# Hybrid DeltaNet and windowed-attention layer on eight cores: where the transposes of the values stand in levels 3 and 5 of the block inverse

## The chip, the cores and the metric

The kernel runs on the eight cores of one Trainium2 chip. The cores share nothing while it runs: each computes the output of 128 latent tokens, and does alone all that those need. The time is device microseconds of the slowest core. Times named "of the trace" are microseconds from the first instruction of core 5, the slowest core of the profiled execution, unless another core is named. PE is TensorE (PEld its weight loads), DVE is VectorE, ACT is ScalarE, POOL is GpSimd and SP the engine that issues most DMAs.

## What is computed

One layer of a diffusion backbone: a token mixer of two branches (a gated DeltaNet in both directions, and windowed attention), then a convolutional feed-forward network. The change lies in the DeltaNet branch. For each of 8 heads it computes, in chunks (64 tokens in the reference, 128 in the kernel):

```
a_mat = where(strict, beta * (k k^T) * decay, 0)          # strictly lower, one per chunk
rhs   = concat(v * beta, k * beta * exp(gc))
sol   = triangular_solve(I + a_mat, rhs)                  # "unit_diagonal=True"
...
def step(s, xs):                                          # scan over the chunks
    v_new = u_i - w_i @ s
    o_i   = qg_i @ s + qk_i @ v_new
    s     = s * g_last + kd_i^T @ v_new
```

with q, k and v each passed through a centred convolution of 5 taps and SiLU first. The kernel does not solve for a right-hand side: it computes the inverse of (I + a_mat) for all chunks, and multiplies.

## The kernel before

**Stages.** `start_stage` (norms, modulation), `own_stage` (attention, gates, q; PE begins it at 102.9 us), `delta_net` (the DeltaNet; its first weights are fetched at 319.9 us) and `late_stage` (projections and the feed-forward network; it begins at about 1035 us). Every engine has its own list of instructions, written by hand in program order; semaphores join them, and an instruction that waits holds back all that stand behind it on its engine.

**A head.** `delta_net` runs 8 heads one after the other. PE's list for a head is `pe_prepare` (k k^T, keys transposed, q k), `pe_inverse` (the inverse) and `pe_chain` (the scan over the chunks). A head works on 11 chunks and, by direction, on 15 units, of which 13 are inverted by levels.

**The inverse.** Seven levels (`lv` 0 to 6, block sizes 1 to 64) refine the inverse x and its transpose y, all 13 units at once, in two groups q = 0 (7 units) and q = 1 (6 units), each with a bank of PSUM. A level is a ring through three engines:

1. `p` on PE (L1251): 13 small products of b and x.
2. DVE multiplies with the level's mask and writes `p_masked` (L1722), once for each group.
3. `x` on PE (L1263 and L1265): one product with the identity and 7 or 6 small ones for each group.
4. ACT copies the result into `x_half` (L1543), once for each group.
5. `y` on PE (L1278): 13 small products that turn x.
6. ACT copies into `y_half` (L1546), and the next level's `p` needs both.

Between these steps stand fills: `filler` gives PE three or four products (L1164, 440 or 438 columns, float32r) of the projection of the next head's keys and values, in 18 slots, three in each of levels 0 to 5. The last head has no next one and so no fills.

**The values.** DVE convolves the values of the head (L1628, L1631; the last three operations behind its masks of level 2), ACT applies SiLU to all of them in one instruction (L1510, `v_conv`) behind its copies of level 2, with a load of its function table ahead. ACT's copies of level 3 stand behind that SiLU in ACT's list. PE then turns the values chunk by chunk (L1199, `pe_turn_values`): 8 chunks into banks 7 and 6 in level 3, 3 more into bank 7 in level 5. DVE scales the turned values (L1682) behind its masks of level 4 and of level 6; the first reader on PE is `pe_chain`.

Ahead of the turned values PE waits for the SiLU (`silv`), for two copies of level 2 (`qtc`) and for the gate of the head before (`fin`) in level 3, and for the first scaled values (`vhd`) in level 5.

Of the kernel before, what the change touches and what calls it, by code (L numbers as in the profile page):

```python
# [1015 lines left out]
def delta_net(core, d):  # L1016

    nc, vec, mats, split = core.nc, core.vec, core.mats, core.split
    with ExitStack() as st:
# [100 lines left out]
        def halves(t, q, s, odd):  # L1120
            a, b = UG[q]
            return t[:, a:b, :].rearrange("p c (b two s) -> p c b two s", two=2, s=s)[:, :, :, odd, :]

        def packed(b, q, s):
            n = UG[q][1] - UG[q][0]
            return bank[b][:, 0:n * P // 2].rearrange("p (c b s) -> p c b s", c=n, s=s)
# [17 lines left out]
        def pe_proj(pe, h, first, last):  # L1144

            for g, k, v in PM[first:last]:
                tile, (t0, n) = g // 3, GRP[g % 3]
                out = bank[GROUP_BANK[g]][:, 0:n]
                if k == 0 and v == 0:

                    pe.wait_ge(w_split, 2 * h + tile + 1)
                    if g >= 3:
                        pe.wait_ge(evac, h * 6 + 3)
                    if h and g == 0:
                        pe.wait_ge(evac, h * 6)
                        pe.wait_ge(krc, h)
                    if h and g == 1:
                        pe.wait_ge(bqd, h * 4)
                    if h and g == 2:
                        pe.wait_ge(kdd, h * 5)  # L1160
                    if h and g >= 3:
                        pe.wait_ge(ed, h * 4)
                        pe.wait_ge(ea, h * 2)
                mm = pe.matmul(out, (w_lo if v == 2 else w_hi)[tile][:, k, :], (core.h_lo if v == 1 else core.h_hi)[:, k, t0:t0 + n],  # L1164
                               start=(k == 0 and v == 0), stop=(k == KT - 1 and v == 2))
                if k == KT - 1 and v == 2:
                    mm.then_inc(grp, 1)
# [22 lines left out]
        def pe_turn_o(pe, h):  # L1190

            pe.wait_ge(ynd, h + 1)
            pe.transpose(bank[6][:, 0:P], o[:, 0, :], mats[:, C_ID, :])
            pe.matmul(bank[6][:, P:P + 2], o[:, 1, :], mats[:, C_ID, P - 2:P], start=True, stop=True).then_inc(otd, 1)

        def pe_turn_values(pe, h, kb):
            a, b = KB[kb]
            for c in range(a, b):
                mm = pe.transpose(bank[V_BANK[kb]][:, (c - a) * P:(c - a + 1) * P], chunk(v_c, c), mats[:, C_ID, :])  # L1199
            mm.then_inc(vtd, 1)  # L1200
# [24 lines left out]
        def pe_inverse(pe, h):  # L1225
# [9 lines left out]
            def p(n):  # L1235
                lv, q = divmod(n, 2)
                a, b = UG[q]

                pe.wait_ge(bhd, h * 4 + (2, 4)[q])
                if lv:  # L1240

                    pe.wait_ge(yev, h * N + n - 1)
                    x_made(n - 2)
                    pe.wait_ge(pmd, h * N + n - 1)
                if lv == 0:

                    even = core.id_h[:, 0:P:2]
                    pe.matmul(packed(q, q, 1).rearrange("p c b s -> p c (b s)"), id_e[:, :], even.unsqueeze(1).broadcast_to([P, b - a, P // 2]), start=True, stop=False)
                for u in range(a, b):
                    x = half(x_h, u, 1 << lv, 0) if lv else even.unsqueeze(2)  # L1250
                    mm = pe.matmul(packed(q, q, 1 << lv)[:, u - a], b_h[:, u, :], x, start=(lv > 0), stop=(lv > 0 or u == b - 1))  # L1251
                mm.then_inc(pd, 1)

            def x(n):
                lv, q = divmod(n, 2)
                a, b = UG[q]
                pe.wait_ge(pmd, h * N + n + 1)
                pe.wait_ge(yev, h * N + n - 1)
                if lv == 1:
                    pe.wait_ge(kdd, h * 5 + TOK_DONE[q])  # L1260
                if h * M + n - 3 > 0:
                    pe.wait_ge(xev, h * M + n - 3)
                pe.matmul(packed(2 + q, q, 1 << lv), core.id_h[:, :], halves(x_h, q, 1 << lv, 0), start=True, stop=False)  # L1263
                for u in range(a, b):
                    mm = pe.matmul(bank[2 + q][:, (u - a) * P // 2:(u - a + 1) * P // 2], y_h[:, u, :], pm[:, q, u - a, :],  # L1265
                                   start=False, stop=(u == b - 1))
                mm.then_inc(xp, 1)

            def y(n):
                lv, q = divmod(n, 2)  # L1270
                a, b = UG[q]
                x_made(n)
                if h * N + n - 1 > 0:
                    pe.wait_ge(yev, h * N + n - 1)
                pe.wait_ge(unit_y, h + 1)
                turn = core.id_h[:, :].rearrange("p (b two s) -> p b two s", two=2, s=1 << lv)[:, :, 1, :]
                for u in range(a, b):
                    mm = pe.matmul(packed(q, q, 1 << lv)[:, u - a], x_h[:, u, :], turn, start=True, stop=True)  # L1278
                mm.then_inc(yp, 1)

            def filler(slot):
                if h + 1 < HEADS and slot < LEVEL_SLOTS:
                    at = lambda n: PREPARE_PM + n * (HALF_PM - PREPARE_PM) // LEVEL_SLOTS
                    pe_proj(pe, h + 1, at(slot), at(slot + 1))
            for lv in range(LEVELS):
                for q in range(2):
                    p(2 * lv + q)
                filler(3 * lv)
                if lv == 3:

                    pe.wait_ge(silv, h + 1)
                    pe.wait_ge(qtc, h * 2 + 2)
                    if h:
                        pe.wait_ge(fin, h * 2)
                    pe_turn_values(pe, h, 0)
                    pe_turn_values(pe, h, 1)
                if lv == 5:
                    pe.wait_ge(vhd, h * 5 + TOK_DONE[0])
                    pe_turn_values(pe, h, 2)
                if lv:  # L1300
                    for q in range(2):
                        x(2 * lv + q)
                filler(3 * lv + 1)
                for q in range(2):
                    y(2 * lv + q)
                filler(3 * lv + 2)
                if lv == 1 and h:
                    pe.wait_ge(qkm, h + 1)
                    pe_turn_o(pe, h - 1)
                if lv == 2:  # L1310
                    pe.wait_ge(qkm, h + 1)
                    if h + 1 < HEADS:
                        pe.wait_ge(evac, (h + 1) * 6 + 1)
                    for n in range(2):
                        pe.transpose(bank[7][:, n * P:(n + 1) * P], qkd[:, 2 + n, :], mats[:, C_ID, :])
                    pe.wait_ge(bud, h + 1)
                    pe.transpose(bank[7][:, 2 * P:3 * P], ut[:, U_BB, :], mats[:, C_ID, :]).then_inc(qtd, 1)
# [568 lines left out]
        with nc.Block() as block:  # L1886
# [37 lines left out]
            def _(pe):  # L1924
# [26 lines left out]
                for h in range(HEADS):  # L1951
                    pe_prepare(pe, h)
                    pe_inverse(pe, h)
                    pe_chain(pe, h)
# [298 lines left out]
```

## Time and profile before

| | us |
|---|---|
| three runs | 1206.49, 1209.94, 1212.45 |
| median | 1209.94 |
| the profiled execution | 1217.85 |
| its span on the slowest core, core 5 | 1216.1 |
| spans of the eight cores | 1203.5 to 1216.1 |

| engine, core 5 | busy us | share of the span |
|---|---|---|
| PE | 1038.2 | 85% |
| PEld | 894.8 | 74% |
| DVE | 662.1 | 54% |
| ACT | 464.4 | 38% |
| POOL | 195.7 | 16% |

How to read it: the shares are means over stages with different limits, so they don't tell what a change in one head's level 3 is worth. For that one reads which wait ends last in that place, and whether what comes behind it follows at once. The granted clock is the share of 2.4 GHz that TensorE was given: 1.00 is 2.4 GHz, 0.50 is 1.2 GHz, a mean between the two is a stretch with some of each. The ends of matmuls are modelled; their starts are what is read here.

### The profile page before, as it was taken

The numbers are of one execution on the slowest core, as the hardware profiler recorded it, in microseconds if no ns is written. First come the engines' busy times: TensorE is split into PE (matmuls) and PEld (weight loads), VectorE is DVE, ScalarE is ACT, GpSimd is POOL, SyncE is SP. The second block draws the span as 40 slices with busy tenths as digits, with TensorE's granted clock in tenths as the row PEclk, the third lists the DMA queues.
The fourth block names the chain that finished last, engine by engine and source line by source line (L and its number), as shares of the span: only waits on it lengthen the run. The fifth ranks groups of instructions, "written<-read, shape, count | busy, mean of one in ns | idle before, by whom it ended". The sixth has DMA issues, their size and how long they took to land. (4 is left out here: it accounts for less than half of the span.)

```text
span 1216.1 us, 22000 instructions; the slowest of 8 cores (1203.5 to 1216.1 us)
## 1 busy us (share of the span) xinstructions
PE 1038.2 (85%) x8697; PEld 894.8 (74%) x8697; DVE 662.1 (54%) x1515; ACT 464.4 (38%) x1172; POOL 195.7 (16%) x187
## 2 busy tenths in 40 slices
PE   5776899999895798889988988989899677789999
PEld 2434679888684687677777876867778656789998
DVE  0681075443165767666767676666676744146630
ACT  3370122333134545455465455454654553020000
POOL 0360000000233033023221330332121200000000
PEclk9857999999997999998999999989999887798889
DMA  9986781444311011110110110101101000899924
GB/s 279 291 250 175 224 264 54 122 149 147 105 52 40 1 51 40 51 40 2 51 40 2 51 41 21 55 17 51 40 1 34 23 1 1 268 327 308 321 86 146
DMA packets 52697, 128.35 MB, mean 106 GB/s; under 512 B 4452, under 2 KB 31796, under 8 KB 51573
## 3 DMA queue, kind: packets, MB, share of 16 engines
q1 hardware_dynamic: 52597, 126.95, 32.4%
q8 instruction: 71, 1.16, 0.4%
q14 instruction: 29, 0.24, 0.1%
HBM read 126.30 MB, written 0.63 MB: 104 GB/s over the span
## 5 line engine op out<-in xcount | busy, mean ns | idle before, releaser
L1164 PE MATMUL dn_bank<-h_hi,dn_w_lo 128*128 128x440 f32 (+1 forms) x384 | 148.2, 386 | 0.0
L1164 PE MATMUL dn_bank<-h_hi,dn_w_hi 128*128 128x440 f32 (+1 forms) x384 | 146.0, 380 | 0.7 <-ACT conv_in L1493 0.7
L1164 PE MATMUL dn_bank<-h_lo,dn_w_hi 128*128 128x440 f32 (+1 forms) x384 | 143.6, 374 | 0.0
L232 PE MATMUL ps_late<-h,late_w 128*128 128x130 f32 x704 | 90.2, 299 | 4.0 <-DVE h L2128 4.0
L232 PEld LDWEIGHTS ps_late<-h,late_w 128*128 128x128 f32 x704 | 90.1, 214 | 4.2 <-issue 4.2
L232 PE MATMUL ps_own<-h_attention,own_w 128*128 128x130 f32 (+1 forms) x640 | 83.2, 288 | 8.5 <-DMA own_w<-in_w_aq 4.8
L1722 DVE TENSOR_TENSOR p_masked<-dn_bank,constants 128x448 f16<-128x448 f32 x96 | 52.1, 584 | 63.1 <-PE dn_bank L1251 62.4
L232 PEld LDWEIGHTS ps_own<-h_attention,own_w 128*128 128x128 f32 x640 | 79.2, 201 | 9.9 <-issue 8.1
L1861 POOL TENSOR_TENSOR decay_rows<-decay_rows,constants 128x512 f32<-128x512 f32 (+1 forms) x32 | 38.4, 1230 | 285.7 <-DMA decay_rows<-decay_rows_dram 285.7
L1543 ACT ACTIVATE x_half<-dn_bank 128x448 f16<-128x448 f32 x96 | 45.2, 515 | 85.4 <-PE dn_bank L1265 84.8
L1164 PEld LDWEIGHTS dn_bank<-h_hi,dn_w_hi 128*128 128x128 f32 x384 | 73.3, 191 | 3.5 <-issue 1.1
L1164 PEld LDWEIGHTS dn_bank<-h_lo,dn_w_hi 128*128 128x128 f32 x384 | 73.0, 190 | 3.1
L1164 PEld LDWEIGHTS dn_bank<-h_hi,dn_w_lo 128*128 128x128 f32 x384 | 73.0, 190 | 2.8
L1631 DVE SCALAR_TENSOR_TENSOR v_conv<-conv_in,vectors,v_conv 128x436 f32<-128x436 f32 (+2 forms) x96 | 70.5, 734 | 1.9
L1546 ACT ACTIVATE y_half<-dn_bank 128x448 f16<-128x448 f32 x112 | 53.9, 534 | 34.5 <-PE dn_bank L1278 33.5
L1212 PE MATMUL dn_bank<-k_normed 128*128 128x128 f32 x176 | 35.0, 386 | 37.2 <-DVE k_normed L1647 37.2
L1631 DVE SCALAR_TENSOR_TENSOR k_normed<-conv_in,vectors,k_normed 128x436 f32<-128x436 f32 (+2 forms) x96 | 64.6, 673 | 2.9
L1212 PEld LDWEIGHTS dn_bank<-k_normed 128*128 128x128 f32 x176 | 33.1, 292 | 38.7 <-DVE k_normed L1647 28.2
L1695 DVE SCALAR_TENSOR_TENSOR decay_then_b_then_u<-dn_bank,decay_columns,decay_then_b_then_u 128x128 f32<-128x128 f32 x120 | 31.9, 342 | 34.3 <-ACT decay_then_b_then_u L1526 31.3
L1263 PE MATMUL dn_bank<-x_half,identity_half 128*128 128x448 f16 x96 | 36.2, 378 | 13.1 <-DVE p_masked L1722 13.0
L1575 ACT ACTIVATE w_scaled<-dn_bank,decay_columns 128x128 f32<-128x128 f32 x64 | 20.1, 364 | 65.7 <-PE dn_bank L1409 65.6
L232 PE MATMUL ps_late<-ffn_act,down_w 128*128 128x128 f32 x352 | 41.9, 285 | 0.0
(330 smaller groups left out, 2275.8 us busy)
## 6 DMA issues: line engine op xcount, KB each, us to landing
late_w<-in_w_up SPq DMA_DIRECT2D x44, 512.0 KB, 10.1
mix_w_ada<-in_w_ada SPq DMA_DIRECT2D x16, 1024.0 KB, 12.4
down_w<-in_w_down SPq DMA_DIRECT2D x8, 1408.0 KB, 10.4
ffn_w_ada<-in_w_ada SPq DMA_DIRECT2D x8, 1024.0 KB, 9.3
dn_w_raw<-in_w_dn SPq DMA_DIRECT2D x16, 512.0 KB, 4.9
decay_rows<-decay_rows_dram SPq DMA_DIRECT2D x8, 960.0 KB, 4.7
x_line<-in_xT SPq DMA_DIRECT2D x8, 853.0 KB, 16.8
key_rows<-key_rows_dram SPq DMA_DIRECT2D x8, 640.0 KB, 3.2
```

The lines of the kernel that those rows point to most:

```text
L232: mm = pe.matmul(out, w[:, k, :], x(k), start=(k == 0), stop=(k == self.kt - 1))
L1164: mm = pe.matmul(out, (w_lo if v == 2 else w_hi)[tile][:, k, :], (core.h_lo if v == 1 else core.h_hi)[:, k, t0:t0 + n], start=(k == 0 and ...
L1212: mm = pe.matmul(bank[KK_BANK[kb]][:, (c - a) * P:(c - a + 1) * P], chunk(kn, c), chunk(kn, c), start=True, stop=True)
L1263: pe.matmul(packed(2 + q, q, 1 << lv), core.id_h[:, :], halves(x_h, q, 1 << lv, 0), start=True, stop=False)
L1543: act.activation(halves(x_h, q, 1 << lv, 0), packed(2 + q, q, 1 << lv), ACT.Copy).then_inc(xev, 1)
L1546: act.activation(halves(y_h, q, 1 << lv, 1), packed(q, q, 1 << lv), ACT.Copy).then_inc(yev, 1)
L1575: act.activation(wv[:, lane, :], bank[lane][:, P:2 * P], ACT.Copy, scale=col[:, K_KAP, h, u:u + 1]).then_inc(wd, 1)
L1631: ins = dve.scalar_tensor_tensor(out=out[:, a:b], in0=src[:, a + t:b + t], scalar=vec[:, at:at + 1], in1=out[:, a:b], op0=ALU.mult, op1=AL ...
L1695: ins = dve.scalar_tensor_tensor(out=ut[:, u, :], in0=bank[KK_BANK[kb]][:, (c - 4 * kb) * P:(c - 4 * kb + 1) * P], scalar=col[:, K_BSC, h, ...
L1722: dve.tensor_tensor(pm[:, q, 0:k, :].rearrange("p c (b s) -> p c b s", s=1 << lv), packed(q, q, 1 << lv), level_mask(lv, q), ALU.mult).the ...
L1861: pool.tensor_tensor(rows[:, a:b, :], rows[:, a:b, :], mats[:, C_NEG, :].unsqueeze(1).broadcast_to([P, b - a, P]), ALU.add).then_inc(rows_ ...
```

## The change

In `pe_inverse`, two pieces trade places within a level: the two `x` products and the level's second fill come first, and the transposes of the values with their waits follow, directly ahead of `y`. In the levels without transposes the order stays as it was. No instruction is added or taken away, and no other engine's list changes.

```
@@ -1286,6 +1286,10 @@
                 for q in range(2):
                     p(2 * lv + q)
                 filler(3 * lv)
+                if lv:
+                    for q in range(2):
+                        x(2 * lv + q)
+                filler(3 * lv + 1)
                 if lv == 3:
 
                     pe.wait_ge(silv, h + 1)
@@ -1297,10 +1301,6 @@
                 if lv == 5:
                     pe.wait_ge(vhd, h * 5 + TOK_DONE[0])
                     pe_turn_values(pe, h, 2)
-                if lv:
-                    for q in range(2):
-                        x(2 * lv + q)
-                filler(3 * lv + 1)
                 for q in range(2):
                     y(2 * lv + q)
                 filler(3 * lv + 2)
```

PE's list in level 3 of the first head, before: from the end of the first fill (L1164) to `y` (L1278). L1199 are the 8 transposes, L1263 and L1265 the two `x` products.

```order
L1164 MATMUL dn_bank<-h_hi,dn_w_lo 128x440
L1199 MATMUL dn_bank<-constants,v_conv 128x128 x8
L1263 MATMUL dn_bank<-x_half,identity_half 128x448
L1265 MATMUL dn_bank<-p_masked,y_half 128x64 x7
L1263 MATMUL dn_bank<-x_half,identity_half 128x384
L1265 MATMUL dn_bank<-p_masked,y_half 128x64 x6
L1164 MATMUL dn_bank<-h_hi,dn_w_hi 128x440
L1164 MATMUL dn_bank<-h_lo,dn_w_hi 128x440
L1164 MATMUL dn_bank<-h_hi,dn_w_lo 128x440
L1278 MATMUL dn_bank<-identity_half,x_half 128x64 x13
```

The same place with the change:

```order
L1164 MATMUL dn_bank<-h_hi,dn_w_lo 128x440
L1263 MATMUL dn_bank<-x_half,identity_half 128x448
L1265 MATMUL dn_bank<-p_masked,y_half 128x64 x7
L1263 MATMUL dn_bank<-x_half,identity_half 128x384
L1265 MATMUL dn_bank<-p_masked,y_half 128x64 x6
L1164 MATMUL dn_bank<-h_hi,dn_w_hi 128x440
L1164 MATMUL dn_bank<-h_lo,dn_w_hi 128x440
L1164 MATMUL dn_bank<-h_hi,dn_w_lo 128x440
L1199 MATMUL dn_bank<-constants,v_conv 128x128 x8
L1278 MATMUL dn_bank<-identity_half,x_half 128x64 x13
```

The 8 transposes went from ahead of `x` to behind the second fill. Level 5 of the same head, before, on PE:

```order
L1164 MATMUL dn_bank<-h_lo,dn_w_hi 128x438
L1199 MATMUL dn_bank<-constants,v_conv 128x128 x3
L1263 MATMUL dn_bank<-x_half,identity_half 128x448
L1265 MATMUL dn_bank<-p_masked,y_half 128x64 x7
L1263 MATMUL dn_bank<-x_half,identity_half 128x384
L1265 MATMUL dn_bank<-p_masked,y_half 128x64 x6
L1164 MATMUL dn_bank<-h_hi,dn_w_lo 128x438
L1164 MATMUL dn_bank<-h_hi,dn_w_hi 128x438
L1164 MATMUL dn_bank<-h_lo,dn_w_hi 128x438
L1278 MATMUL dn_bank<-identity_half,x_half 128x64 x13
```

And with the change:

```order
L1164 MATMUL dn_bank<-h_lo,dn_w_hi 128x438
L1263 MATMUL dn_bank<-x_half,identity_half 128x448
L1265 MATMUL dn_bank<-p_masked,y_half 128x64 x7
L1263 MATMUL dn_bank<-x_half,identity_half 128x384
L1265 MATMUL dn_bank<-p_masked,y_half 128x64 x6
L1164 MATMUL dn_bank<-h_hi,dn_w_lo 128x438
L1164 MATMUL dn_bank<-h_hi,dn_w_hi 128x438
L1164 MATMUL dn_bank<-h_lo,dn_w_hi 128x438
L1199 MATMUL dn_bank<-constants,v_conv 128x128 x3
L1278 MATMUL dn_bank<-identity_half,x_half 128x64 x13
```

Here the 3 transposes moved in the same way.

## Rows read from the trace of the kernel before

**Rows 1.** PE's waits from 380 to 1010 us: total, times, longest.

```profile
PE dn_bank L1212 <- DVE k_normed L1647: 26.9, 7, 3.8
PE dn_bank L1199 <- ACT v_conv L1510: 18.2, 8, 2.9
```

**Rows 2.** Timeline, level 3 of head 0: start, us, engine, line, [idle before].

```profile
405.66 1.09 DVE L1722 TENSOR_TENSOR p_masked<-dn_bank,constants 128x448 f16<-128x448 f32 x2
...
406.11 0.36 PE L1164 MATMUL dn_bank<-h_hi,dn_w_lo 128*128 128x440 f32 x1
...
407.31 1.30 ACT L1510 ACTIVATE v_conv<-v_conv 128x1314 f32<-128x1314 f32 x1
...
408.67 1.09 PE L1199 MATMUL dn_bank<-constants,v_conv 128*128 128x128 f32 x8 [2.19 <-ACT v_conv L1510]
...
409.60 0.35 PE L1263 MATMUL dn_bank<-x_half,identity_half 128*128 128x448 f16 x1
...
409.99 0.33 PE L1263 MATMUL dn_bank<-x_half,identity_half 128*128 128x384 f16 x1
...
410.19 0.93 ACT L1543 ACTIVATE x_half<-dn_bank 128x448 f16<-128x448 f32 x2 [1.57 <-PE dn_bank L1265]
...
411.01 0.56 PE L1278 MATMUL dn_bank<-identity_half,x_half 128*128 128x64 f16 x13
...
412.28 0.55 PE L1251 MATMUL dn_bank<-x_half,b_half 128*128 128x64 f16 x13
...
412.70 1.09 DVE L1722 TENSOR_TENSOR p_masked<-dn_bank,constants 128x448 f16<-128x448 f32 x2 [4.18 <-PE dn_bank L1251]
```

**Rows 3.** Windows, core 5: from each head's SiLU end to level 4's first `p`.

```profile
core 5: us, PE busy (x) PEld busy (x) DVE busy (x) ACT busy (x) POOL busy (x), PEclk, DMA share, GB/s
408.61:412.28 3.67, 3.61 (x43) 3.00 (x44) 0.00 (x0) 1.78 (x6) 0.00 (x0) 1.00 0.00 0
489.57:494.84 5.27, 5.22 (x44) 4.12 (x44) 0.00 (x0) 1.89 (x5) 0.00 (x0) 0.68 0.00 0
...
981.63:986.12 4.49, 4.10 (x36) 3.28 (x37) 0.00 (x0) 1.60 (x4) 0.00 (x0) 0.62 0.01 4
sum 36.51, PE 35.76 PEld 29.27 DVE 0.00 ACT 14.49 POOL 0.00; mean PE 4.47 PEld 3.66 DVE 0.00 ACT 1.81 POOL 0.00
```

**Rows 4.** Timeline, ACT: the SiLU of the values of heads 1 and 2.

```profile
488.27 1.30 ACT L1510 ACTIVATE v_conv<-v_conv 128x1314 f32<-128x1314 f32 x1
...
570.78 1.30 ACT L1510 ACTIVATE v_conv<-v_conv 128x1314 f32<-128x1314 f32 x1
```

**Rows 5.** Timeline, ACT: SiLU of the keys (three instructions), then a copy.

```profile
442.93 1.47 ACT L1498 ACTIVATE k_normed<-k_normed 128x436 f32<-128x436 f32 x3
444.31 0.51 ACT L1493 ACTIVATE conv_in<-dn_bank 128x440 f32<-128x440 f32 x1
```

**Rows 6.** Windows, core 5: a stretch with 1.00 us of idle PE.

```profile
452.50:461.00 8.50, 7.50 (x52) 7.12 (x52) 5.89 (x15) 3.41 (x11) 0.27 (x1) 1.00 0.23 80
```

**Rows 7.** Timeline, level 5 of head 0.

```profile
416.56 1.09 DVE L1722 TENSOR_TENSOR p_masked<-dn_bank,constants 128x448 f16<-128x448 f32 x2
...
417.02 0.36 PE L1164 MATMUL dn_bank<-h_lo,dn_w_hi 128*128 128x438 f32 x1
...
417.21 0.49 PE L1199 MATMUL dn_bank<-constants,v_conv 128*128 128x128 f32 x3
...
417.54 0.35 PE L1263 MATMUL dn_bank<-x_half,identity_half 128*128 128x448 f16 x1
...
417.93 0.33 PE L1263 MATMUL dn_bank<-x_half,identity_half 128*128 128x384 f16 x1
```

**Rows 8.** Spans of the two slowest cores, with their mean granted clocks.

```profile
core 5: 1216.1 us, clock 0.919
core 6: 1215.3 us, clock 0.914
```

**Rows 9.** Windows, core 6: the sum of its eight stretches as in rows 3.

```profile
sum 34.94, PE 34.20 PEld 27.96 DVE 0.00 ACT 14.53 POOL 0.00; mean PE 4.28 PEld 3.50 DVE 0.00 ACT 1.82 POOL 0.00
```

More of the change, by code:

```diff
@@ L1288, in pe_inverse @@
                 filler(3 * lv)
+                if lv:
+                    for q in range(2):
+                        x(2 * lv + q)
+                filler(3 * lv + 1)
                 if lv == 3:
@@ L1299, in pe_inverse @@
                     pe_turn_values(pe, h, 2)
[L1300 to L1303, printed above, removed]
                 for q in range(2):
```

## The prediction, made before the changed kernel had run

> **What bounds the kernel now.** I read three views in this order. The page's shares come first and settle nothing here: PE is busy 85% of the span, but that is a mean over stages. PE's waits within the DeltaNet stage [rows 1] show where PE is made to stand: 26.9 us, seven times, for the normalized keys at the start of a head, which this change doesn't touch, and 18.2 us, eight times, ahead of the transposes L1199 until ACT has made the SiLU of the values. That second wait, 2.3 us a head, is the place of the change. The timeline of level 3 in head 0 [rows 2] shows what ends last there. The last product of the first fill starts at 406.11 and ends at 406.47. PE then stands for 2.19 us until the SiLU ends at 408.61, and starts the transposes at 408.67. DVE had finished both masked products by 406.75 (405.66 + 1.09), so the x products lacked nothing but their place in the list: they start at 409.60, behind the transposes.
>
> Does a microsecond saved here reach the end? Two things say yes. Behind the wait the ring runs in step with PE: DVE stands idle for 4.18 us ahead of its mask of level 4 [rows 2] and starts it 0.42 us after PE's p (412.28 to 412.70). And the trace holds a natural trial. From the end of the SiLU to the first p of level 4 head 0 takes 3.67 us at a granted clock of 1.00, and head 1 takes 5.27 us at a mean clock of 0.68 [rows 3], 1.60 us more. From SiLU to SiLU the head that begins with the first takes 488.27 - 407.31 = 80.96 us, the one that begins with the second 570.78 - 488.27 = 82.51 us [rows 2, 4], 1.55 us more. What level 3 loses the whole head loses, nearly to the full; so what it gains should be kept as well.
>
> **The change, part by part.** Nothing is removed or added, so the busy time of every engine stays; only waits and the clock can move. No DMA is issued from PE's list, and no other engine's list changes, so ACT's SiLU should end at the same distance from level 2 as now.
>
> *Level 3, at full clock.* In head 0 from the start of x to the start of y is 411.01 - 409.60 = 1.41 us [rows 2]: the two x products and the second fill. They now run inside the wait. x on the first group can start when the fill ends, and on the second when its mask is done, at about 406.80. From the second group's x to y is 411.01 - 409.99 = 1.02 us, so PE reaches the transposes at about 407.8, and its last fill product drains by about 408.0. The SiLU still ends at 408.61. PE's wait falls from 2.19 to about 0.65 us and stays a wait for the SiLU. Then come the transposes (408.67 to 409.60, 0.93 us), y, and p 1.27 us behind it (411.01 to 412.28). From SiLU to p that is 0.06 + 0.93 + 1.27 = 2.26 us in place of 3.67: 1.41 us a head.
>
> What is queued behind the wait: now y instead of x. y needs x_half, which ACT copies behind its SiLU. The two copies take 0.93 us [rows 2] and run beside the transposes, which take as long: each group's copy is done as y comes to it. That ACT goes from SiLU to a copy without a pause is not seen in this place, as it waited for PE there. The nearest row is the SiLU of the keys: three instructions end at 444.40, and the copy behind them starts at 444.31 [rows 5]. So I take a pause of nothing.
>
> *Level 3, the clock.* Behind the wait the granted clock is 1.00 in head 0 and a mean of 0.68 in head 1, the levels being 2.4 and 1.2 GHz [rows 3]. Of the five other heads with fills two look like the first and three like the second; the last head stands apart. All eight stretches together take 36.51 us. Where PE stood for only 1.00 us of 8.50 us the clock stayed at 1.00 [rows 6]. A wait of 0.65 us resembles that more than it resembles 2.19 us, so I expect the clock to stay up in level 3. Then every head but the last takes 2.26 us, 15.8 in all. The last has no fills to put into its wait and runs its stretch at 0.62 now; I estimate 2.5 us, between 2.26 at full clock and 2.26 / 0.62 = 3.6. Together 18.3 us, that is 18.2 less than 36.51.
>
> In the Trainium skill, the page "TensorE: Matmul & The Clock Gate" (Part 4: PE-mode transpose) says that the full clock does not engage for transposes as it does for other matmuls. Here the 8 transposes of head 0 start over 0.93 us and run in a stretch with a clock of 1.00 [rows 2, 3], so they can run at full clock; whether a wait with transposes behind it holds the clock no row shows, and this is the second case below.
>
> *Level 5.* PE doesn't wait ahead of these transposes. From the first transpose to x is 417.54 - 417.21 = 0.33 us [rows 7], and that now lies between x and y. x comes earlier, but not by all of it: the mask of the second group is done at 417.65 (416.56 + 1.09), so its x moves from 417.93 to about 417.70, by 0.23 us. y is thus later by 0.33 - 0.23 = 0.1 us. Bounds: nothing lost (ACT's copy of x_half, earlier by 0.23, could have held y), or 0.49 us, the whole length of the three transposes. I take 0.1, since both edges are rows of the same level; 0.8 us for 8 heads.
>
> *Sum.* Core 5: 18.2 - 0.8 = 17.4 us. Core 6, second slowest [rows 8], spends 34.94 us in its eight stretches [rows 9], so it gains 34.94 - 18.3 - 0.8 = 15.8. They come to 1216.1 - 17.4 = 1198.7 and 1215.3 - 15.8 = 1199.5, and the slowest core, now core 6, gains the kernel 16.6 us. The profiled execution took 1217.85 us with a span of 1216.1; it would take 1201.3. It was slower than all three runs; carried over to their median, 1209.94 - 16.6 = 1193.3, and I say 1193.
>
> **The rivals.**
>
> *The clock falls behind the shorter wait as often as now.* For it: the wait stays, and the transposes still stand behind it. Against: [rows 6]. Then the 1.41 us remain, 9.9 us for seven heads, with about 0.9 from the last (4.49 - 3.6) and 0.8 lost in level 5: 10.0 us, 1200. With level 5 at its dear end (8 x 0.49 = 3.9) it is 6.9 us, 1203. This is also where the page's rule on transposes would lead.
>
> *The gain is given back before the next head starts.* A transfer or a POOL step that does not follow PE would have to end last there. The time would be 1208 to 1211. Against it speaks the natural trial above, in which 1.55 of 1.60 us stayed.
>
> *DVE takes the gain and level 5 costs it all.* If DVE were last ahead of level 4's mask, level 3 would give nothing, and the transposes of level 5 would lie on the path at full length, 0.49 us, or twice that at half clock: 3.9 to 7.8 us slower, 1214 to 1218. It decides only if DVE's idle time ahead of that mask is shorter than the gain of 1.41 us; it is 4.18 [rows 2].
>
> **How the numbers follow.** The forecast gets 0.68, the clock rival 0.20, the gain given back 0.08, the slower case 0.04. The range takes in the first two. Its upper end is the clock rival's dear end, 1203. Its lower end: level 5 at no loss gives 0.8 us more, the last head up to 0.2, and the three runs lie up to 3.5 us below their median, so 1188. About 0.5%, 6 us here, is what a measurement can tell from no change. Both first cases are over that: faster 0.88. The given-back case and part of the slower one are within it: 0.09. Slower 0.03.
>
> **What would show each step.** In PE's waits the eight waits of L1199 for the SiLU fall from 18.2 us to about 6 (seven of 0.65, and a longer one in the last head). From the end of the SiLU to level 4's first p it is 2.26 us in the heads with fills. ACT's first copy of level 3 starts at the end of the SiLU, and no longer 1.57 us behind it. The stretches behind the SiLU show a clock of 1.00. The mean clock of core 5 rises a little above 0.919, and the wait for the keys, 26.9 us, stays. From p of level 5 to p of level 6 it is 0.1 us longer. The prediction is wrong if the time from SiLU to SiLU shortens by less than the stretches do, or if low clocks turn up in other places in the same number.

## The result, and the profile after

The changed kernel takes 1193.47 us (median of its runs; 1191.33, 1193.29 and 1193.64 undisturbed, one run with four cores at a low clock took 1283.09), against 1208.22 before. The ratio is 0.9872 with a 95% interval of 0.9824 to 0.9919: faster by 14.75 us by the medians, with 1 outside the interval, and 0.5 us from the predicted 1193.

The profiled execution took 1193.29 us; its slowest core is core 1, where it was core 5 before [rows 8].

```profile
core 1: 1191.5 us, clock 0.927
...
core 5: 1187.2 us, clock 0.934
```

PE's waits in the DeltaNet stage, core 1, from 390 to 1020 us (total, times, longest), to be read beside [rows 1]:

```profile
PE dn_bank L1212 <- DVE k_normed L1647: 26.9, 7, 3.8
...
PE dn_bank L1199 <- ACT v_conv L1510: 5.5, 8, 0.8
```

The wait for the keys is what it was. The wait for the SiLU fell from 18.2 us to 5.5 in all. The timeline of level 3 in head 0, core 1 (start, us, engine, line, idle time before), answers to [rows 2]:

```profile
414.75 1.08 DVE L1722 TENSOR_TENSOR p_masked<-dn_bank,constants 128x448 f16<-128x448 f32 x2
...
415.43 0.36 PE L1263 MATMUL dn_bank<-x_half,identity_half 128*128 128x448 f16 x1
...
415.89 0.34 PE L1263 MATMUL dn_bank<-x_half,identity_half 128*128 128x384 f16 x1
...
416.40 1.30 ACT L1510 ACTIVATE v_conv<-v_conv 128x1314 f32<-128x1314 f32 x1
...
417.61 0.91 ACT L1543 ACTIVATE x_half<-dn_bank 128x448 f16<-128x448 f32 x2
417.76 1.09 PE L1199 MATMUL dn_bank<-constants,v_conv 128*128 128x128 f32 x8 [0.67 <-ACT v_conv L1510]
418.69 0.54 PE L1278 MATMUL dn_bank<-identity_half,x_half 128*128 128x64 f16 x13
...
419.94 0.55 PE L1251 MATMUL dn_bank<-x_half,b_half 128*128 128x64 f16 x13
...
420.36 1.09 DVE L1722 TENSOR_TENSOR p_masked<-dn_bank,constants 128x448 f16<-128x448 f32 x2 [2.75 <-PE dn_bank L1251]
```

Both x products (415.43 and 415.89) now run while ACT still loads the function table for the SiLU (from 415.11 for 1.28 us), and the fill behind them starts before the load ends, at 416.24. The SiLU follows and ends at 417.70. ACT goes on to the copies of level 3 at once (417.61, 0.09 us before the end that is shown for the SiLU), without the 1.57 us of waiting for PE that it had. The transposes start at 417.76, y right behind them at 418.69. DVE's idle time ahead of level 4's mask shrank from 4.18 to 2.75 us and is still idle time: nothing but PE is waited for there.

Windows on core 1 from the end of each SiLU to the first p of level 4 (length, busy times, granted clock as the last figure but two), answering to [rows 3]; left out are five heads with 2.24 to 2.26 us at 1.00:

```profile
417.70:419.94 2.24, 2.18 (x25) 1.95 (x25) 0.00 (x0) 1.66 (x6) 0.00 (x0) 1.00 0.00 0
498.20:500.44 2.24, 2.19 (x26) 1.96 (x26) 0.00 (x0) 1.66 (x5) 0.00 (x0) 1.00 0.00 0
...
978.12:980.16 2.04, 1.48 (x22) 1.38 (x23) 0.00 (x0) 1.46 (x5) 0.00 (x0) 1.00 0.00 0
sum 17.74, PE 16.80 PEld 15.08 DVE 0.00 ACT 13.13 POOL 0.00; mean PE 2.10 PEld 1.88 DVE 0.00 ACT 1.64 POOL 0.00
```

On no core does a head with fills show a low clock there any more (0 of 56 stretches; before it was 29 of 56). Level 5 of head 0, core 1, answering to [rows 7]:

```profile
424.22 1.09 DVE L1722 TENSOR_TENSOR p_masked<-dn_bank,constants 128x448 f16<-128x448 f32 x2
...
425.37 0.34 PE L1263 MATMUL dn_bank<-x_half,identity_half 128*128 128x384 f16 x1
...
426.40 0.49 PE L1199 MATMUL dn_bank<-constants,v_conv 128*128 128x128 f32 x3
426.73 0.54 PE L1278 MATMUL dn_bank<-identity_half,x_half 128*128 128x64 f16 x13
```

From the first transpose to y it is 0.33 us, and the level as a whole (from PE's p to the next p) went from 4.10 to 4.19 us in the mean.

So far all is as forecast. The heads are not. The SiLU of the values of heads 1 and 2 on core 1 start here (ACT's timeline; that of head 0 at 416.40 above):

```profile
496.90 1.30 ACT L1510 ACTIVATE v_conv<-v_conv 128x1314 f32<-128x1314 f32 x1
...
576.50 1.30 ACT L1510 ACTIVATE v_conv<-v_conv 128x1314 f32<-128x1314 f32 x1
```

The first head takes 80.50 us, the second 79.60, and so it goes on by turns: 80.59, 79.61, 80.75, 79.62. The long ones are the ones in whose beginning the clock stays low for longer. Windows of 10 us from the first product behind the key wait of heads 1, 2 and 3 (clock as the last figure but two), core 1 after the change:

```profile
473.00:483.00 10.00, 10.00 (x55) 9.55 (x56) 5.19 (x18) 6.57 (x19) 6.74 (x7) 0.72 0.00 0
...
553.40:563.40 10.00, 9.96 (x71) 9.42 (x72) 5.48 (x19) 6.62 (x19) 6.70 (x7) 0.83 0.01 2
...
633.00:643.00 10.00, 9.95 (x53) 9.61 (x54) 5.18 (x18) 6.63 (x19) 6.68 (x7) 0.69 0.00 1
```

The same place before, core 5, heads 1 and 2:

```profile
465.20:475.20 10.00, 9.98 (x71) 9.44 (x72) 5.50 (x19) 6.60 (x19) 6.72 (x7) 0.83 0.00 0
...
547.70:557.70 10.00, 9.98 (x71) 9.44 (x72) 5.50 (x19) 6.60 (x19) 6.72 (x7) 0.83 0.01 2
```

At a mean clock of 0.83 the heads take the short time; at 0.69 to 0.72 they take about 1 us more. The other cores show the same (0.69 to 0.74, and 0.6 to 1.1 us more), but for core 2, where two heads at 0.84 and 0.85 take 80.1 and 80.2 us. It looks as if part of what level 3 won from the clock was paid back here; e6 tests that.

One warning on the two profiled executions: they differ by 24.6 us (1217.85 to 1193.29), 10 more than the medians. From the SiLU of head 0 to that of head 7 the mean of the eight cores fell from 572.6 to 559.8 us, by 12.8. From the end of the last SiLU to the end of the program it fell from 230.2 to 214.6 us, and of that only some 2 us (4.4 to 4.6 against 2.0 to 2.8 in the last head's level 3) can be the change: the run of experiment e2, with level 3 in the old order, has 217.7 us there. The late projections ran at a lower clock in the profiled execution of before: 299 ns a product on core 5 at 0.88 over the last 132 us of PE's work, 278 ns on core 1 after the change at 0.99 over the last 120 us. The experiments are therefore read by the stretch from SiLU to SiLU, and by the ratios.

### The profile page after: what moved, and what is told of

Its sections match the earlier page's. It is cut to its first block and busy times, and to the rows that moved or that the text cites. A ratio compares the mean times of both kernels' runs of the same rounds, so it can differ in the third digit from the quotient of the medians.

```text
span 1191.5 us, 22000 instructions; the slowest of 8 cores (1178.9 to 1191.5 us)
## 1 busy us (share of the span) xinstructions
PE 1023.4 (86%) x8697; PEld 880.6 (74%) x8697; DVE 663.0 (56%) x1515; ACT 463.0 (39%) x1172; POOL 195.7 (16%) x187
## 5 line engine op out<-in xcount | busy, mean ns | idle before, releaser
L1164 PE MATMUL dn_bank<-h_hi,dn_w_lo 128*128 128x440 f32 (+1 forms) x384 | 149.1, 388 | 0.0
L1164 PE MATMUL dn_bank<-h_hi,dn_w_hi 128*128 128x440 f32 (+1 forms) x384 | 146.3, 381 | 0.7 <-ACT conv_in L1493 0.7
L1164 PE MATMUL dn_bank<-h_lo,dn_w_hi 128*128 128x440 f32 (+1 forms) x384 | 144.3, 376 | 0.0
L232 PEld LDWEIGHTS ps_own<-h_attention,own_w 128*128 128x128 f32 x640 | 80.9, 204 | 18.0 <-issue 16.2
L232 PE MATMUL ps_late<-h,late_w 128*128 128x130 f32 x704 | 80.6, 278 | 4.0 <-DVE h L2128 4.0
L232 PEld LDWEIGHTS ps_late<-h,late_w 128*128 128x128 f32 x704 | 80.5, 194 | 4.2 <-issue 4.2
L1164 PEld LDWEIGHTS dn_bank<-h_hi,dn_w_hi 128*128 128x128 f32 x384 | 73.5, 192 | 3.5 <-issue 1.1
L1164 PEld LDWEIGHTS dn_bank<-h_lo,dn_w_hi 128*128 128x128 f32 x384 | 73.4, 191 | 3.3
L1164 PEld LDWEIGHTS dn_bank<-h_hi,dn_w_lo 128*128 128x128 f32 x384 | 73.4, 191 | 2.8
L1212 PE MATMUL dn_bank<-k_normed 128*128 128x128 f32 x176 | 37.4, 404 | 37.2 <-DVE k_normed L1647 37.2
L1212 PEld LDWEIGHTS dn_bank<-k_normed 128*128 128x128 f32 x176 | 35.5, 311 | 38.6 <-DVE k_normed L1647 28.2
L1263 PE MATMUL dn_bank<-x_half,identity_half 128*128 128x448 f16 x96 | 34.8, 363 | 11.2 <-DVE p_masked L1722 11.1
L1852 POOL CAST dn_w_hi<-dn_w_raw 128x1024 fp32r<-128x1024 f32 x16 | 16.6, 1037 | 146.6 <-DMA dn_w_raw<-in_w_dn 146.6
```

Of the source, the lines that this page charges most:

```text
L232: mm = pe.matmul(out, w[:, k, :], x(k), start=(k == 0), stop=(k == self.kt - 1))
L1212: mm = pe.matmul(bank[KK_BANK[kb]][:, (c - a) * P:(c - a + 1) * P], chunk(kn, c), chunk(kn, c), start=True, stop=True)
L1852: pool.tensor_copy(w_hi[j][:, :, :], raw[j][:, :, :]).then_inc(w_himade, 1)
```

## The experiments

All times from SiLU to SiLU are means of the eight cores of the profiled execution. "Usual head" is the time that most heads, or the short ones of two kinds, take; heads here are the first six intervals of each core, 48 together, as the seventh, ahead of the last head, differs a little (79.75 us on core 1 after the change).

| kernel | 7 heads, us | usual head | longer heads | ratio to before |
|---|---|---|---|---|
| before | 572.6 | 80.96 | 82.4 to 82.7, more than half | 1 |
| changed | 559.8 | 79.63 | 80.1 to 80.8, about half | 0.9872 (0.9824 to 0.9919) |
| changed, again | 560.2 | 79.63 | 80.2 to 81.0, about half | 0.9886 (0.9803 to 0.9968) |
| e1 level 3 only | 558.3 | 79.55 | 80.1 to 80.6 | 0.9895 (0.9831 to 0.9959) |
| e2 level 5 only | 573.4 | 81.06 | 82.5 to 84.1 | 1.0052 (1.0011 to 1.0093) |
| e3 before, SiLU wait filled | 570.6 | 80.96 | 81.5 to 81.9, most | 1.0018 (0.9964 to 1.0073) |
| e4 x ahead, fill behind | 562.6 | 80.24 | 80.7 to 81.3, few | 0.9913 (0.9869 to 0.9957) |
| e5 changed, early table | 554.3 | 78.97 | 79.4 to 80.6, few | 0.9817 (0.9752 to 0.9882) |
| e6 changed, key wait filled | 557.5 | 79.63 | none | 0.9848 (0.9758 to 0.9938) |
| e7 e5 and e6 | 552.5 | 78.96 | none | 0.9803 (0.9742 to 0.9865) |
| e8 before, both waits filled | 567.1 | 80.96 | one of 48 | 0.9950 (0.9910 to 0.9991) |
| e9 e7, level 5 as before | 552.0 | 78.87 | none | none |

**The SiLU wait filled, in the old order (e3).** Eight idle products (`WARM`) keep PE busy in the wait; the way from SiLU to p stays as long as before. They go to bank 7, which the transposes overwrite. The wait for the copies of level 2, which read that bank, moves ahead of them.

```
+                    pe.wait_ge(qtc, h * 2 + 2)
+                    for n in range(WARM):
+                        pe.matmul(bank[7][:, :], core.id_h[:, :], core.id_h[:, :].unsqueeze(1).broadcast_to([P, 4, P]), start=True, stop=True)
                     pe.wait_ge(silv, h + 1)
-                    pe.wait_ge(qtc, h * 2 + 2)
```

> The kernel before, with 8 idle products (identity times identity, 512 columns, into bank 7, which the transposes overwrite right after) put into PE's wait ahead of the transposes of level 3; nothing else moves, so the way from the SiLU to the first p of level 4 is as long as before. Theory (the change gained by two separate things: 1.41 us a head because x and a fill now run in the wait, and 1.6 us in each head in which the long wait pulled the clock to 1.2 GHz): the clock is 1.00 behind the wait in all heads with fills, each stretch from SiLU to p takes 3.67 us, none 5.2 or 5.3, and the time falls by 1.6 us for 3 to 4 heads, about 5 to 6 us, to 1202 to 1203. Rival (the low clock behind the wait comes from the transposes or from elsewhere, not from PE standing still): stretches of 5.2 to 5.3 us stay in 3 or 4 heads of a core, and the time stays at 1208.

Windows of core 6, from the end of the SiLU to p (heads 0 and 2, and the sum), and 10 us from the key wait of heads 1, 2 and 3:

```profile
411.85:415.53 3.68, 3.62 (x44) 3.01 (x44) 0.00 (x0) 1.79 (x6) 0.00 (x0) 1.00 0.00 0
...
574.42:578.09 3.67, 3.62 (x44) 3.01 (x44) 0.00 (x0) 1.79 (x5) 0.00 (x0) 1.00 0.00 0
...
sum 28.96, PE 27.89 PEld 23.12 DVE 0.00 ACT 14.07 POOL 0.00; mean PE 3.49 PEld 2.89 DVE 0.00 ACT 1.76 POOL 0.00
...
468.40:478.40 10.00, 9.96 (x70) 9.43 (x71) 5.48 (x19) 6.62 (x19) 6.70 (x7) 0.83 0.00 0
...
549.40:559.40 10.00, 9.97 (x60) 9.52 (x61) 5.19 (x18) 6.61 (x19) 6.71 (x7) 0.73 0.01 2
...
631.00:641.00 10.00, 9.98 (x55) 9.54 (x56) 5.19 (x18) 6.60 (x19) 6.73 (x7) 0.72 0.01 2
```

The first half of the theory held: with PE's idle time ahead of the transposes down from 2.20 to 0.46 us, all 56 stretches run at 1.00 and take 3.67 us, so the low clock there came from PE standing still, and not from the transposes. The second half failed: the time did not fall by the 5 to 6 us expected (1.0018, 0.9964 to 1.0073). The stretches gained 5.8 us in the mean of the cores (31.5 to 25.7 over seven heads), the heads only 2.0 (572.6 to 570.6). Behind the key wait the clock is now 0.72 to 0.73 in heads 2 and 3 where it was 0.83, and such heads take 81.5 to 81.9 us in place of 80.96.

**Both waits filled, in the old order (e8).** As e3, with 14 more idle products (`WARM_KEYS`) ahead of the wait for the keys, into bank 0, which the next products overwrite:

```
+            if h:
+                for n in range(WARM_KEYS):
+                    pe.matmul(bank[0][:, :], core.id_h[:, :], core.id_h[:, :].unsqueeze(1).broadcast_to([P, 4, P]), start=True, stop=True)
             pe.wait_ge(knd, (h + 1) * NKN)
```

> The kernel before with idle products in both waits: 8 in the wait for the SiLU in level 3, 14 in the wait for the keys at the start of heads 1 to 7. Theory (a head of the old order takes 80.96 us whenever the clock stays up at both waits, and one of the new order 79.64; all else is the clock): every head takes 80.9 to 81.1 us, the seven heads together 566 to 568 us, 5 to 6 less than before, and against the changed kernel with a filled key wait (557.5 us) what is left is the order alone, 9.2 us. Time about 1202 to 1204. Rival (filling the key wait makes the heads no faster here, the 81.9 us of the run with one filled wait come from elsewhere): heads of 81.7 to 81.9 us stay, 570 to 571 us together.

Windows of core 0, 10 us from the key wait of heads 1 and 2:

```profile
466.50:476.50 10.00, 8.81 (x71) 8.00 (x72) 5.53 (x19) 6.57 (x19) 6.75 (x7) 1.00 0.00 0
...
547.40:557.40 10.00, 8.81 (x71) 7.99 (x72) 5.51 (x19) 6.58 (x19) 6.74 (x7) 1.00 0.00 0
```

PE's idle time ahead of the first product falls from 3.84 to 0.82 us. As expected: 80.9 to 81.0 us a head, 567.1 together, ratio 0.9950. One head of 48 took 82.08 us at a clock of 1.00 in both places, and why is not known. With the clock at 1.00 in both places the old order takes 80.96 us a head. That is also what its heads took with one low stretch of 0.83 behind the key wait and none behind the SiLU: that low stretch is free.

**The key wait filled, in the new order (e6).** The same 14 products in the changed kernel.

> The changed kernel with 14 idle products (identity times identity, 512 columns, into bank 0, which the next products overwrite) put into PE's wait for the normalized keys at the start of heads 1 to 7. Theory (what level 3 won from the clock was partly given back behind the key wait, as a low clock that lasts twice as long in some heads): the clock stays at 1.00 at the start of the heads, all seven heads take the same time, 79.6 us or less, the two or three of 80.6 are gone: at least 2 to 3 us less in the heads, and up to 15 us if the single low stretch costs PE its whole 1.7 us too; so 1180 to 1191. Rival (the longer heads come from DVE, POOL or a transfer that ends last): some heads still take 1 us more than the others and the sum of the heads stays at 559 to 561 us.

Windows of core 7, 10 us from the key wait of heads 1 and 2:

```profile
469.40:479.40 10.00, 8.83 (x72) 8.00 (x73) 5.57 (x19) 6.54 (x19) 6.79 (x7) 1.00 0.00 0
...
549.00:559.00 10.00, 8.81 (x72) 7.98 (x73) 5.56 (x19) 6.54 (x19) 6.79 (x7) 1.00 0.00 0
```

All 48 heads now take 79.59 to 79.65 us, and the seven heads 557.5 us on every core (557.4 to 557.6). The long heads are gone, the short ones are no shorter: only the longer low stretch costs, 2.3 us in all for the changed kernel. The upper end of what I expected, 15 us, fell. With e8 this parts the change into two: the order alone, at 1.00 behind both waits in either kernel, is 567.1 - 557.5 = 9.6 us for seven heads; the clock is 5.5 us lost before (572.6 - 567.1) and 2.3 after, so 3.2.

**Each level alone (e1, e2).** In e1 the moved block is limited to all levels but 5 (`if lv != 5`), in e2 to all but 3, and the old place keeps the rest.

> Only level 3 in the new order, level 5 as before. Theory: the whole gain is in level 3; stretches from SiLU to p of 2.25 us in the heads with fills; from p of level 5 to p of level 6 4.10 us as before, 0.1 less than with the whole change; the time is 0.8 us under the changed kernel's 1193.5, which a measurement can't tell from it. Rival (level 5 helps as well): the time is above the changed kernel's by more than 3 us.

> Only level 5 in the new order, level 3 as before. Theory: each head loses 0.1 us in level 5 (p to p 4.19 in place of 4.10), the wait of 2.19 us for the SiLU stays with its low clock in about half of the heads, and the time is 1208 to 1209, not to be told from before. Rival (level 5 brings a share of the gain): 1200 or less.

In e1 the stretch from SiLU to p is 2.24 us and level 5 takes 4.10 us: the whole gain with 0.09 us a head less to pay (79.55 against 79.63). In e2 level 5 takes 4.19 us, the wait of 2.2 us and its low clock stay, and a usual head takes 81.06 us, 0.10 more. Both are as the theory had them by the trace; the measured ratio of e2, 1.0052 with 1.0011 to 1.0093, is worse than the 0.06% that 0.1 us a head would make, and the trace does not show where the rest lies (its seven heads together are 0.8 us longer than before, and two heads, on cores 6 and 7, have the longer low stretch behind the key wait).

**x ahead, the fill behind (e4).**

```
                         x(2 * lv + q)
-                filler(3 * lv + 1)
                 if lv == 3:
...
+                filler(3 * lv + 1)
                 for q in range(2):
                     y(2 * lv + q)
```

> In levels 3 and 5 only the x products stand ahead of the transposes; the second fill stays behind them. Theory: x hides 0.7 of the 1.41 us, the wait for the SiLU in level 3 is 0.67 + 0.70 = 1.4 us, and the stretch from SiLU to p takes 2.25 + 0.70 = 2.95 us where the clock stays up; against the changed kernel 0.7 us a head is lost, 5 us, so 1198 to 1199 if a wait of 1.4 us leaves the clock alone. If a wait of 1.4 us pulls it down as one of 2.2 us did, 3 to 4 heads a core show stretches of over 4 us and the time is about 1204. Rival (the fill as cover is worth nothing, x alone brings the gain): 1193 to 1194 with a stretch of 2.25 us.

PE's waits on core 2 from 390 to 1020 us, then the window from SiLU to p of head 2:

```profile
PE dn_bank L1199 <- ACT v_conv L1510: 10.3, 8, 1.4
```

```profile
573.09:575.95 2.86, 2.81 (x28) 2.36 (x29) 0.00 (x0) 1.66 (x5) 0.00 (x0) 1.00 0.00 0
```

The wait is 1.36 us and the stretch 2.86 us, against 1.4 and 2.95 expected; the clock stays at 1.00 in all 56 stretches. A usual head takes 80.24 us, 0.61 more than with the fill ahead, so the fill is worth its length as cover. Few heads are long in this kernel, and the seven heads lose 2.8 us, not the 5 that I had put down. The times (0.9913) can't be told from the changed kernel's.

**The function table early (e5), and with the key wait filled (e7).** In the changed kernel ACT gets a SiLU of one column right behind its decays:

```
+            act.activation(warm[:, :], core.eps[:, 0:1], ACT.Silu)
             for vb, (a, b) in enumerate(VB):
                 act.wait_ge(bqd, h * 4 + vb + 1)
```

> The changed kernel with one more ACT instruction a head: a SiLU of one column right behind the decays, so that the load of the function table (1.28 us) happens there, where ACT waits for DVE anyway, and no longer ahead of the SiLU of the values. Theory (what still holds level 3 is the end of the SiLU, and its table load is part of it): no table load stands ahead of the SiLU of the values, PE's wait ahead of the transposes (0.67 us) is gone, a head takes 0.6 to 0.7 us less (79.6 becomes 78.9 to 79.0), the kernel about 5 us less than the changed one, 1188 to 1189. Rival (the copies of level 3 or PE's own work hold it by now): under 0.2 us a head, no change that can be measured.

> Both of the above in the changed kernel. Theory: the two gains lie in different places of a head and add up, 0.65 us a head and what the filled key wait gives alone; every head takes 79.0 us or less, and the kernel is faster than the changed one by 7 us or more. Rival (each removed wait only moves the low clock to the next one): no more than the better of the two alone.

Timeline of e5, head 1 of core 2: the table load and the small SiLU, and then level 3.

```profile
469.80 1.28 ACT L1536 ACT_TABLE_LOAD   x1
471.09 0.20 ACT L1536 ACTIVATE silu_early<-eps_column 128x1 f32<-128x1 f32 x1
...
487.24 1.30 ACT L1511 ACTIVATE v_conv<-v_conv 128x1314 f32<-128x1314 f32 x1
...
488.43 0.93 ACT L1545 ACTIVATE x_half<-dn_bank 128x448 f16<-128x448 f32 x2
...
489.19 1.04 PE L1200 MATMUL dn_bank<-constants,v_conv 128*128 128x128 f32 x8
490.06 0.54 PE L1279 MATMUL dn_bank<-identity_half,x_half 128*128 128x64 f16 x13
...
491.32 0.55 PE L1252 MATMUL dn_bank<-x_half,b_half 128*128 128x64 f16 x13
```

The load lies where ACT waits for DVE: the changed kernel stands idle for 1.20 us there in head 1 of core 1, ahead of its first copy into `b_half`, and here that copy follows the small SiLU without idle time. In level 3 the SiLU starts without one, and PE comes to the transposes after it has ended (488.54): no wait is left before them. A head takes 78.97 us, 0.66 less, as expected. With both edits every head takes 78.96 us and the seven 552.5 us, 7.3 less than the changed kernel; 0.9803 (0.9742 to 0.9865) is the lowest ratio measured here; of the 1208.22 us before it makes 1184.4. Its interval overlaps the changed kernel's, so what parts the two is the heads in the trace.

**Level 5 back to the old order (e9).**

> Level 3 in the new order, level 5 in the old, the early load of the function table and the filled key wait together. Theory: against the same with both levels in the new order (heads of 78.96 us, together 552.5) level 5 gives back 0.09 us a head: 78.87 us a head, 551.9 together, and a time that can't be told from 1186.5. Rival (level 5 in the new order matters once the wait in level 3 is gone): heads of 79.1 us or more.

78.87 us a head and 552.0 us together: the 0.09 us is there also when the wait in level 3 is gone. No ratio can be given for this kernel, so its gain over e7 is read from the heads alone; its fastest run took 1182.31 us, where that of e7 took 1182.11.

## Why the prediction was right, and where not

*What is waited for, and what a head passes on.* Right. The wait ahead of L1199 was the place; e6 and e8, with the clock at 1.00 behind both waits, show that the order's gain reaches the end of every head.

*Level 3 at full clock: 2.26 us in place of 3.67, a wait of 0.65.* Measured 2.24 to 2.26 and 0.66 to 0.69. The choice to give ACT no pause between SiLU and copy held: the copy starts at 417.61 with the SiLU ending at 417.70.

*Level 5: 0.1 us a head.* Measured 0.09 (4.10 to 4.19, and e1 against the change).

*The clock in level 3.* The mechanism was right: no low clock behind a wait of 0.67 us, nor behind one of 1.36 (e4), and e3 shows that it is PE's standing still that brings it. The page "TensorE: Matmul & The Clock Gate" of the Trainium skill (Part 4: PE-mode transpose) had been weighed as a reason for the other way; here the 8 transposes behind the wait start over 0.93 us at a clock of 1.00 in every head with fills, so this trace doesn't agree: nothing of it is seen in this kernel.

*The price of the clock.* This is the step that failed. The prediction took "1.60 us more" from one head with a low clock and counted each of them as gained, 6.4 us on core 5 and 4.8 on core 6 (5.8 in the mean of the cores), and had the rest of the clock stay as it was. Measured: 3.2 us net. The low stretch at the key wait, which had cost nothing at 0.83, lasts longer in 21 of the 48 heads of the changed kernel, 0.6 to 1.1 us each, 2.3 us a core in all. The natural trial, one head against the next, couldn't show that, because the kernel before had no such stretch: the 10 us behind its key waits have 0.83 to 0.85 on every core. The prediction named the sign of it ("if the time from SiLU to SiLU shortens by less than the stretches do"): the stretches of heads 0 to 6 shortened by 15.8 us, 0.6 of which level 5 took, and SiLU to SiLU by 12.8. Why the low clock behind the key wait lasts longer in some heads is settled only in part. The wait itself is 3.84 us long in all of them, so its length does not part them. In the last half microsecond of the wait core 1 has a clock of 0.50 ahead of the long stretches (those that start at 473.00, 633.00 and 793.30) and of 1.00 ahead of the short ones (553.40, 713.60 and 874.00). On all cores of before, of the changed kernel and of e1 to e5, no head whose clock was still at 1.00 there shows the long stretch. So in the long ones the clock had fallen before PE began again; in some of the short ones it had too, so that alone does not make them long. What sets the moment of the fall is open; that a filled wait ends it is shown by e6.

*The sum.* 16.6 us were forecast, 14.75 measured. Order 9.6, clock 3.2, last head about 2 make 14.8. The last head took 2.0 to 2.8 us for its stretch, 2.5 was estimated. That the forecast time came out within 0.5 us is luck in part: it was carried over to a median of 1209.94, and the later median of before is 1208.22.

*The rivals.* The clock falling as often was wrong in place, yet it was nearest to the truth in kind: some of the low clock moved elsewhere. DVE taking the gain did not happen (2.75 us of idle time are left). Giving all back before the next head did not happen either; 2.3 us were.

## What to carry to other kernels

When an engine waits in order for something that the work behind it does not need, put that work ahead of the wait, and count as gained what fits into the wait, here 1.41 of 2.19 us. Price a low clock by the whole round of the loop at each of its waits, since one that is avoided in one place can last longer at the next; keeping TensorE busy in both waits shows what the order alone is worth. Then look at what the wait was for: a function-table load, moved to where ScalarE idles anyway, took away the rest.

## What was not expected of the hardware

The same low clock costs nothing or up to 1.1 us a head by how long it lasts behind the key wait: heads with a mean clock of 0.83 over the 10 us there took as long as heads at 1.00 (79.63 us in e6 and in the short heads of the change). And idle products in one wait (e3) changed the clock at another wait 50 us later, so that 5.8 us won became 2.0.
